# Six slots in place of eight in the ring of gathered rows of the expert stages

## What was changed

The constant that gives the number of slots of the ring goes from 8 to 6. The ring in SBUF then has 6 slots of 8 KB in each partition, there are 6 semaphores for landed gathers, and gather n waits for the sum of expert n - 6. The order of instructions on each engine stays.

```diff
 PH, TOPK, NKEYS = 8, 16, 128
 HC = 2 * PH
-SLOTS = 8
+SLOTS = 6
 NEG = -3.0e38
```

## What the kernel has to compute

```python
# per token: 8 heads x 16 experts, chosen among 16384 by two top-16 searches and one over their sums
def expert_block(args):                 # blocks of 128 tokens
    hb, ib, gb = args                   # h (128 x 1024), ids (128 x 128), gates (128 x 128)
    act = gelu(einsum('btd,bted->bte', hb, u_tab[ib]), approximate=False)
    return einsum('bte,bted->btd', gb * act, v_tab[ib])
```

## The kernel as it stood

| what | value |
|---|---|
| time, median of 3 runs (lowest, highest) | 4957.28 us (4956.16, 4961.01) |
| profiled execution: its time, its span | 4953.23 us, 4951.5 us |
| busy: PE, DVE, ACT, POOL | 86%, 57%, 38%, 32% |
| gather queue (q0), share of 16 DMA engines | 65.7% |
| gathers: packets, MB | 184320, 1342.26 |
| HBM traffic over the span | 305 GB/s |

### Its profile

How to read it: one execution, slowest core, us unless ns; L and a number is a source line. 1 busy time by engine, 2 the same in 40 slices (tenths; PEclk the granted TensorE clock), 3 DMA queues, 4 the chain that set the end, 5 groups by cost and what they waited for, 6 DMA issues and landing times. The chain is left out here.

```text
span 4951.5 us, 44233 instructions
## 1 busy us (share of the span) xinstructions
PE 4247.2 (86%) x13470; PEld 2075.0 (42%) x13470; DVE 2835.5 (57%) x6696; ACT 1873.2 (38%) x5308; POOL 1596.3 (32%) x1414
## 2 busy tenths in 40 slices
PE   5999899978888888888888886999868888888887
PEld 3665366433433334333343332446533333333332
DVE  2331298236666666666666664206456666666665
ACT  1110265014444444444444443105234444444443
POOL 0000175004444444444444442000034444444443
PEclk8999899989999999999999998999989999999999
DMA  4542000449999999999999997200199999999998
GB/s 192 192 175 100 24 1 1 161 167 420 420 420 419 418 419 414 415 409 419 417 411 419 416 414 319 79 28 2 68 378 419 420 420 418 415 413 418 414 415 349
DMA packets 218686, 1515.00 MB, mean 306 GB/s; under 512 B 25464, under 2 KB 26424, under 8 KB 47824
## 3 DMA queue, kind: packets, MB, share of 16 engines
q0 software_dynamic: 184320, 1342.26, 65.7%
q1 hardware_dynamic: 34128, 169.91, 8.9%
HBM read 1495.20 MB, written 16.88 MB: 305 GB/s over the span
## 5 line engine op out<-in xcount | busy, mean ns | idle before, releaser
L1069 PE MATMUL ps<-pe_ring,pe_diag 128*128 128x512 f32 x5120 | 2489.2, 623 | 489.2 <-ACT pe_diag L1137 481.3
L1024 POOL DMA_INDIRECT pe_ring<-in_peer_uv,pe_ids x1280 | 1388.7, 1085 | 2677.2 <-PE ps L1069 1744.1
L1279 DVE CUSTOM_DVE_ANT_0 pe_ring<-pe_ring,pe_h 128x1024 f32<-128x1024 f32 x1280 | 1568.5, 1225 | 1077.8 <-DMA pe_ring<-in_peer_uv,pe_ids 1077.7
L1069 PEld LDWEIGHTS ps<-pe_ring,pe_diag 128*128 128x128 f32 x5120 | 926.1, 194 | 1898.0 <-ACT pe_diag L1137 1077.0
L1129 ACT ACTIVATE pe_act<-pe_dot 128x1 f32<-128x1 f32 x1280 | 259.5, 203 | 1708.1 <-DVE pe_dot L1279 1706.2
L1137 ACT ACTIVATE pe_diag<-ident,pe_weight 128x128 f32<-128x128 f32 x1280 | 513.8, 401 | 41.9
L1133 ACT ACTIVATE pe_weight<-pe_act,pe_gates 128x1 f32<-128x1 f32 x1280 | 377.3, 295 | 46.6 <-ACT pe_act L1129 0.4
L1039 PE MATMUL ps<-pe_wq,pe_hT 128*128 128x256 f32 x1280 | 293.2, 383 | 1.6 <-ACT pe_hT L1154 1.6
L1039 PEld LDWEIGHTS ps<-pe_wq,pe_hT 128*128 128x128 f32 x1280 | 245.3, 192 | 67.8 <-issue 37.7
L371 PE MATMUL ps<-y 128*128 128x512 f32 (+1 forms) x768 | 256.1, 492 | 6.9 <-DMA y<-in_w_xbc 6.9
L371 PEld LDWEIGHTS ps<-y 128*128 128x128 f32 x768 | 145.6, 192 | 113.2 <-issue 97.0
(11 more groups left out here) (211 smaller groups left out, 3754.3 us busy)
## 6 DMA issues: line engine op xcount, KB each, us to landing
ip_wz<-in_ada_w SPq DMA_DIRECT2D x20, 2048.0 KB, 8.1
pe_ring<-in_peer_uv,pe_ids POOLq DMA_INDIRECT x1280, 15.4
pe_wq<-in_peer_q_w SPq DMA_DIRECT2D x16, 1024.0 KB, 18.8
y<-in_w_xbc SPq DMA_DIRECT2D x24, 512.0 KB, 5.0
ada_w<-in_ada_w SPq DMA_DIRECT2D x4, 2048.0 KB, 13.6
ip_wz<-in_w_z SPq DMA_DIRECT2D x4, 2048.0 KB, 7.8
so_w<-in_ssd_out_w SPq DMA_DIRECT2D x4, 2048.0 KB, 18.5
ap_w<-in_w_qk SPq DMA_DIRECT2D x16, 512.0 KB, 3.4
```

Of the source, the lines that this page charges most:

```text
L1024: pool.indirect_dma_start(out=ring[:, n % SLOTS, :], out_offset=None, in_=ins[f"peer_uv{layer}"], in_offset=bass.IndirectOffsetOnAxis(ap=i ...
L1069: mm = nc.tensor.matmul(k.ps[:, 3 + 2 * (t % 2) + b, :], diag[:, n % NDIAG, :], ring[:, n % SLOTS, D + b * BANK:D + (b + 1) * BANK], start ...
L1279: V.tensor_tensor_reduce(out=ring[:, n % SLOTS, 0:D], in0=ring[:, n % SLOTS, 0:D], in1=h[:, t % 2, :], scale=1.0, scalar=0.0, op0=ALU.mult ...
```

## Measured

The kernel needs nearly the same time, 0.24% more.

Six slots take 4972.53 us (median of 8 runs) against 4957.35 us for eight (median of 8): ratio 1.0024, 95% interval 1.0013 to 1.0035. The change makes the kernel slower, by 15 us between the medians and by 12 us by the ratio (the interval is 6 to 17 us): a fifth or less of the 78 us that were forecast.

The account below looks back on a forecast made before the run. The prediction took transfers to bound the kernel where the change acts, with DMA engines full at 415 GB/s. Lost transfer time of 89 us, less 25, plus 15, gave 4957 + 78 = 5035 us, range 4972 to 5110 us.

Parts of the forecast that it names:

- 89 - 25 + 15: Gather stages: 89 us lost over 80 units, perhaps 25 us off for milder events, maybe 15 us added for uneven DMA engines.
- the transfers bound these stages: Where the ring acts: DMA engines are full at 415 GB/s, so transfer time lost there is not regained.
- a slot goes round in SLOTS x 2.49 us: Ring of gathers: a slot's round takes 19.9 us with eight slots and 14.9 us with six.
- the time from issue to landing would fall from 15.4 to 10.4 us: Gathers in quiet stretches: after 4.54 us until reissue, 15.4 us remain with eight slots, 10.4 us with six.
- 8.0 us is the time of a gather without a queue: Gathers: the shortest landing in the trace, 8.0 us, was taken as the latency without a queue.
- only 2.4 us of reserve are left: Gather queue: the reserve beyond the 8.0 us landing falls from 7.4 us to 2.4 us with six slots.
- the late issues that the prediction read: GpSimd's gather issues: TensorE falls behind in every unit, making one issue 2.74 us and one 3.17 us late.
- this rival: Start of a stage: 8.0 us holds other traffic, late issues stay hidden, time 4957 us; within 0.2% had chance 0.15.
- late issues are lost in full once they pass the reserve: Gathers with six slots: late issues pass the reserve by 0.34 and 0.77 us, some 1.1 us lost in a unit.
- both late issues of every unit would cost: Every unit: both late issues exceed the six-slot reserve, some 1.1 us per unit, 89 us over 80 units.
- The 25 us off for milder units: Some of the 80 units have a milder event, which takes perhaps 25 us off the loss.
- the 15 us for uneven engines: DMA engines finish unevenly, which a short queue no longer hides; this may add 15 us.

## Afterwards

### Why the prediction was wrong

The forecast was 5035 us, 78 us slower (its terms, 89 - 25 + 15, add to 79), with a range from 4972 to 5110 us. What was measured is 4972.53 us, 15 us slower by the medians and 12 us by the ratio: at the very edge of the range. The direction was right, the amount at least five times too large.

Four words are used below. The hold of a slot is the time from the start of its dot product to the next gather's issue into it. What the round of the slot (SLOTS x 2.49 us) leaves after the hold is there for the gather to land; the reserve is what is left of that beyond the time that a gather needs without a queue. The gather phases are the times from first to last dot product of layer 0 and of layer 1, added up: 3247.8 us with eight slots and 3260.2 us with six.

- **That the transfers bound these stages: right.** With eight slots they ran at 417 GB/s in two long windows, with six at 414 and 413.
- **That a slot goes round in SLOTS x 2.49 us, and that the time from issue to landing would fall from 15.4 to 10.4 us: right.** The median measured with six slots is 10.4 us.
- **That 8.0 us is the time of a gather without a queue, so that only 2.4 us of reserve are left: wrong, and this is the step that failed.** With a ring of one slot, where no gather meets another, the median from issue to dot product was 5.43 us, and with six slots the shortest landing was 5.5 us. The reserve over the quiet hold of 4.54 us is then 14.95 - 4.54 - 5.43 = 5.0 us, and the late issues that the prediction read (2.74 and 3.17 us) fit in. The trace of the kernel before shows which gather the 8.0 us belong to. The first two gathers of layer 1 in the timeline, then the second one alone in the gathers' view:

```profile
3632.00 0.94 POOL L1024 DMA_INDIRECT pe_ring<-in_peer_uv,pe_ids  x1 [590.01 <-DVE pe_ids L1260]
3633.24 0.94 POOL L1024 DMA_INDIRECT pe_ring<-in_peer_uv,pe_ids  x1 [0.30 <-issue]
```

```profile
L1024 POOL DMA_INDIRECT pe_ring<-in_peer_uv,pe_ids x1: 938/938/938, 3633.2 to 3633.2; - x1
...
DMA to landing us min/median/max: 8.0/8.0/8.0
```

  It was issued 1.24 us after another gather and moved behind it, so its 8.0 us hold a queue. The gather ahead of it is not in the landing row, which leaves out the gathers into two of the eight slots, slot 0 among them. In the completion events of the trace it ended at 3637.22 us, 5.2 us after its issue. The prediction named this rival itself (8.0 us holds other traffic at the start of a stage), and its premise was right; but the time was not the 4957 us that it gave, because some holds are longer than the two that were read.
- **That late issues are lost in full once they pass the reserve (0.34 and 0.77 us of 2.74 and 3.17 us): wrong in form.** Take a rule by which a gather lands 2.49 us after the one before it or a fixed floor after its issue, whichever is later, and run it over all holds measured with eight slots. A floor of 8.0 us then charges 77 us for six slots, near the forecast, and one of 5.5 us charges nothing; the gather phases grew by 12.4 us. With five slots, where the floor of 5.5 us charges 77 us, 299 us were measured, and with four 807 us in place of 472. The limit is soft: gathers begin to cost clearly more than 2.49 us where they are issued under 5 us ahead of the dot product before theirs (2.73 us at 4 to 5 us ahead, 2.98 us at 3 to 4, with six slots).
- **That both late issues of every unit would cost: wrong.** With TensorE's projection spread over four experts, which takes one of the two away, six slots took 4972.96 us (ratio 1.0025) against 4972.53 us (1.0024) with the projection whole. At five slots the same spreading saved 128 of 299 us, so the mechanism exists and needs a smaller reserve.
- **The 25 us off for milder units and the 15 us for uneven engines had no row behind them.** The first had the wrong direction: a few units are worse than the two events that were read, and they carry the loss. The second has something in the traces: the 16 completions of a gather, one from each DMA engine, are spread over 0.5 us (median, from the completion events in the traces) with one slot, 2.1 us with six and 6.2 us with eight. What that costs was not isolated.

That the kernel did become slower, by just over the 0.2% on which the chance of 0.82 was put, is in part luck: the late issues that the prediction counted are hidden, and others, which it had not seen, are not.

The main cause of the measured outcome: with six slots the gathers run out of time mainly where ScalarE loads a third table, for a square root, at the start of a unit. That happens in 11 of the 80 units. Exp, square root and gelu then need three loads of 1.28 us, and TensorE waits for the first weights meanwhile. The slot of the first expert is held for 9.1 us on average in these units (6.6 us in the others), and its successor has 14.95 - 9.1 = 5.8 us to land. With eight slots the hold is 8.6 us there and 11.3 us are left. These 11 units took 452.0 us with eight slots and 463.1 us with six, which is 11.1 of the 12.4 us by which the gather phases grew. With the roots left out they took 451.9 us with eight slots and 450.0 us with six: the loss in them is gone. The whole gather phases went from 3260.2 to 3249.2 us with six slots, and from 3247.8 to 3245.5 us with eight. The 3.7 us that are left between them lie in the other units, which vary from 2789.4 to 2799.1 us from kernel to kernel; whether six slots cost anything there is open. That the ring's new size moves other tiles in SBUF plays no part that could be measured: with two unused slots added, so that all tiles lay as before, the kernel took 4968.01 us, a ratio of 1.0024 as without them.

Why a gather in the stream needs more time than a lone one was not tested by a run, but the rows point to the uneven engines. After the late issue at 4114.37 us the engines' share fell to 0.75 from 4115.00 to 4116.50 us, while the gather before was still landing (its dot product started at 4117.39). So some engines had already run dry while the slowest was still at work, and a gather that arrives in time for the slowest engine is late for the others.

The Trainium skill, "DMA: Bandwidth & Descriptors", section "Anatomy of one DMA — SWDGE (gpsimd) path", fits such a transfer by about 2.0 us plus its bytes at 436 GB/s; for the 1 MB here that is an estimate of 4.4 us. The trace has 5.43 us from issue to dot product, and that number decides; both stand against 8.0 us. The Trainium skill, "ScalarE: Activation LUTs", section "What ACT_TABLE_LOAD costs", gives about 1283 ns for a load, and adds some 1380 ns of drain for each switch. The trace agrees with the first (1.28 us), but not with the second: with six slots the load for one root starts at 4106.55, 0.01 us after the instruction before it ends (4106.35 + 0.19), and the root itself starts at 4107.84, 0.01 us after the load ends.

### What to carry to other kernels

Size a ring by the worst hold of a slot, not the usual one: take the round of the ring, subtract the longest recurring time from use to next issue, and see whether what is left still exceeds the time that a transfer needs in a full stream (here about 7.5 us, against 5.43 us alone). By this rule seven slots would just do here (7 x 2.49 - 9.4 = 8.0 us, with the hold of 9.4 us read in one of the worst units); that is an estimate, and no run had seven. The time that a transfer needs can't be taken as the minimum of a trace in which the transfers queue, unless one looks up which transfer that was and what was in flight ahead of it; a ring of one slot measures it in one run. Near the limit the loss is gradual and then steep (from eight to six slots 15 us, from six to five 280 us), so a saving of SBUF that looks free by a test with one size fewer may have no slack left.

### What the runs showed of the hardware that was not expected

- A gather of 1 MB in 128 rows of 8 KB takes 5.43 us alone from issue to dot product, but to keep a stream at one in 2.49 us it must be issued about 7.5 us ahead of its own dot product (5 us ahead of the previous one). In the stream with six slots the first and the last of the 16 DMA engines finish one gather 2.1 us apart (median; 0.5 us for a lone gather, 6.2 us with eight slots); that this makes the 2 us was not tested.
- With one slot, the mean granted clock of TensorE over the span was 0.62 (0.96 with eight slots), the median matmul of the expert sums took 1061 ns in place of 592 ns, and the median hold of a slot was 6.34 us (4.83 us with eight slots).
- At the start of a unit with a root TensorE stood idle for 3.58 us, and its granted clock was 0.53 in the 3.6 us behind that (0.55 with eight slots, 0.57 behind an idle time of 2.16 us with the root left out); later in the unit it was 1.00.
